# A hybrid decoder layer with retrieved experts: gathers from a small copied index ring with single waits, in place of pairs of gathers that read the full index list

## The chip, the cores and the metric

The kernel runs on one core of a Trainium2 chip. A core has a matrix engine (TensorE, PE in the rows), a vector engine (VectorE, DVE), a scalar engine (ScalarE, ACT), a general engine (GpSimd, POOL) and a queue engine (SyncE, SP). They share the on-chip memory SBUF and run their own instruction lists, held together by semaphores. Row gathers by an index held in SBUF are issued from GpSimd; weights come by SyncE's queue. Both kinds use the core's 16 DMA engines. The metric is the device time of one execution in microseconds; the runs before took 4207.31, 4210.48 and 4226.58 us, median 4210.48.

## What is computed

One decoder layer, for 1024 prompt tokens and 8 sample tokens, in float32, width 1024. It is a projection, a recurrent mixing (RWKV-7) beside a chunked gMLP, an output projection, then the expert stage (PEER) and a gated input embedding. The expert stage is what matters here. Each token chooses 16 of 16,384 experts for each of 8 heads, so 128 experts per token, and each expert is one row of U and one row of V:

```
eidx = jnp.take_along_axis(cand_idx..., ci, axis=-1)        # 128 indices per token
gate = jax.nn.softmax(cv, axis=-1)
def block(args):
    x_b, e_b, g_b = args
    u_rows = jnp.take(U, e_b, axis=0)
    act = jax.nn.gelu(jnp.einsum('tkd,td->tk', u_rows, x_b)...) * g_b
    v_rows = jnp.take(V, e_b, axis=0)
    return jnp.einsum('tk,tkd->td', act.astype(v_rows.dtype), v_rows)
```

Rows of 4 KB, 128 tokens at a time and 128 experts give 2 x 128 gathers of 512 KB per block of tokens. The prompt has 8 blocks, so there are 2048 gathers, 1.07 GB. The 8 sample tokens have a path of their own at the end.

## The kernel before

Tokens lie on the 128 partitions. The work on a block is spread over iterations: in iteration i the front of block i (projection to choice of experts, stages `norm` to `expert`), the expert sums of block i-1 and the tail of block i-2 run together. Each engine plays the same list of stages and inserts one expert step after every so many units of stage weight (`drive`, `STAGE_WEIGHTS`, `SPREAD` = 123 of the 128 steps). Iterations 0 and 1 are written out, 2 to 7 are a loop with a register i, 8 and the tails are written out again.

The expert stage counts 32 units n of 4 experts j. U rows go to `uring`, V rows to `vring`, with 8 slots of 128x1024 each, so two units. Per expert step, VectorE forms the dot product of a U row with the activations `px` (line 1703) and signals `u_used`. ScalarE applies gelu per unit, VectorE multiplies with the gates (line 1684). V rows are then summed: some by VectorE (line 1696, signals `vve_used`), some by TensorE as a product with a diagonal matrix (line 1024, signals `vpe_used`). `PE_SHARE` says how many of the four go to TensorE: 2 in units 0 to 2, 1 in 3 to 8, 3 in 9 to 12, 2 in 13 to 25, all 4 from 26.

GpSimd does nothing but gather. `expert` issues at odd j the pair U(n+1,j-1), U(n+1,j) and then the pair V(n,j-1), V(n,j). One wait ahead of a pair (lines 688 to 700 are the helpers `gather_u` and `gather_v`) covers both slots: the U pair waits until the dot two units back of its second expert is done, the V pair until both sums two units back are. Each gather reads its index from one column of `eidx`, which VectorE fills in two halves: the first four heads at the end of the block's own iteration (signal `topk_done`), the last four as a `late` choice early in the next one (signal `late_done`, awaited ahead of unit 16). Ahead of the first half's write, VectorE waits for TensorE's sums of unit 15 of the block in work, since it overwrites what those gathers read.

Of the kernel before, what the change touches and what calls it, by code (L numbers as in the profile page):

```python
# [34 lines left out]
P = 128  # L35
# [17 lines left out]
NU, NV = 8, 8  # L53
UNIT = 4
# [137 lines left out]
def build(nc, a, outs):  # L192
# [14 lines left out]
    with ctx:  # L207
# [39 lines left out]
        vring = sb("vring", [P, NV, D])  # L247

# [24 lines left out]
        eidx = sb("eidx", [P, HK], U32)  # L273
# [360 lines left out]
        def _(gp):  # L634
# [44 lines left out]
            def expert_rows(n, j):  # L679

                return bass.IndirectOffsetOnAxis(ap=eidx[:, n * UNIT + j:n * UNIT + j + 1], axis=0)

            def gather_u(i, n, j):
                s = n % 2 * UNIT + j
                if j % 2 == 0:
                    wait_pos(gp, sig("u_used"), (i - 1) * HK + n * UNIT + j + 1 - NU + 1)
                    settle(gp)
                gp.indirect_dma_start(uring[:, s, :], None, peer_u, expert_rows(n, j)).then_inc(sig(f"u{s}_full"), 16)  # L688

            def gather_v(i, n, j):  # L690
                s = n % 2 * UNIT + j
                if j % 2 == 0 and (not isinstance(i, int) or i > 1 or n >= 2):
                    old = (n - 2) % UNITS
                    if j in pe_experts(old) or j + 1 in pe_experts(old):
                        gp.wait_ge(sig("vpe_used"), summed(pe_experts, i, n - 2, j + 1))
                        settle(gp)
                    if j in ve_experts(old) or j + 1 in ve_experts(old):
                        gp.wait_ge(sig("vve_used"), summed(ve_experts, i, n - 2, j + 1))
                        settle(gp)
                gp.indirect_dma_start(vring[:, s, :], None, peer_v, expert_rows(n, j)).then_inc(sig(f"v{s}_full"), 16)  # L700

            def expert(i, n, j):

                if n == 0 and j == 0:
                    gp.wait_ge(sig("topk_done"), i)
                    settle(gp)
                    for jj in range(UNIT):
                        gather_u(i, 0, jj)
                if n + 1 < UNITS:
                    if j == 0 and n + 1 == UNITS // 2:  # L710
                        gp.wait_ge(sig("late_done"), i)
                        settle(gp)
                    if j % 2:
                        gather_u(i, n + 1, j - 1)
                        gather_u(i, n + 1, j)
                if j % 2:
                    gather_v(i, n, j - 1)
                    gather_v(i, n, j)
# [1040 lines left out]
```

## Time and profile before

| | |
|---|---|
| median of 3 runs | 4210.48 us |
| profiled execution | 4210.48 us, span 4208.7 us |
| granted TensorE clock, mean | 0.87 |
| busy: TensorE, VectorE, GpSimd, ScalarE | 73%, 73%, 57%, 21% |
| gathers (software queue) | 1082 MB, 68.5% of 16 DMA engines |
| weights and the rest (hardware queue) | 315 MB, 20.5% |
| read from HBM over the span | 332 GB/s |

The engines' shares are averages over stages that differ much, and none is near 100%. In the slices of the span the DMA engines stand at 8 to 9 tenths from the fourth slice on. A block takes about 470 us, so the pattern of busy shares comes back every 4.5 slices. GpSimd's busy time is that of issuing gathers; the short gap after each is not in it.

### The profile page before, as it was taken

The numbers are of one execution on the slowest core, as the hardware profiler recorded it, in microseconds if no ns is written. First come the engines' busy times: TensorE is split into PE (matmuls) and PEld (weight loads), VectorE is DVE, ScalarE is ACT, GpSimd is POOL, SyncE is SP. The second block draws the span as 40 slices with busy tenths as digits, with TensorE's granted clock in tenths as the row PEclk, the third lists the DMA queues.
The fourth block names the chain that finished last, engine by engine and source line by source line (L and its number), as shares of the span: only waits on it lengthen the run. The fifth ranks groups of instructions, "written<-read, shape, count | busy, mean of one in ns | idle before, by whom it ended". The sixth has DMA issues, their size and how long they took to land. (4 is left out here: it accounts for less than half of the span.)

```text
span 4208.7 us, 42465 instructions
## 1 busy us (share of the span) xinstructions
PE 3061.1 (73%) x11794; PEld 1728.6 (41%) x11794; DVE 3065.9 (73%) x6161; ACT 867.3 (21%) x1753; POOL 2406.9 (57%) x2113
## 2 busy tenths in 40 slices
PE   6746787768776787768776787768786787753776
PEld 3742455336532455325532454335542454211431
DVE  2457876779577886879578886779578886788582
ACT  1111212222121212222121211222121211220112
POOL 1016775567556674557556674568556675565541
PEclk8778889889998899879998899889998899886678
DMA  4069899999999899989999899999999899998975
GB/s 158 31 217 389 320 356 379 382 342 354 369 360 401 288 375 359 377 317 361 358 349 403 289 369 360 367 338 352 361 348 402 297 366 380 355 357 306 352 263 196
DMA packets 453887, 1399.77 MB, mean 333 GB/s; under 512 B 44129, under 2 KB 55681, under 8 KB 453650
## 3 DMA queue, kind: packets, MB, share of 16 engines
q0 software_dynamic: 297216, 1082.26, 68.5%
q1 hardware_dynamic: 156434, 314.66, 20.5%
q8 instruction: 110, 1.80, 0.2%
q14 instruction: 127, 1.04, 0.1%
HBM read 1386.84 MB, written 9.93 MB: 332 GB/s over the span
## 5 line engine op out<-in xcount | busy, mean ns | idle before, releaser
L688 POOL DMA_INDIRECT uring<-in_peer_u_dram,eidx x1024 | 1182.1, 1154 | 1074.1 <-issue 573.1
L1024 PE MATMUL peer_acc<-vring,dg 128*128 128x512 f32 x2368 | 1264.0, 679 | 407.9 <-ACT dg L1072 382.5
L700 POOL DMA_INDIRECT vring<-in_peer_v_dram,eidx x1024 | 1195.0, 1167 | 627.5 <-PE peer_acc L1024 319.3
L1703 DVE CUSTOM_DVE_ANT_0 uring<-uring,px 128x1024 f32<-128x1024 f32 x1024 | 1239.7, 1221 | 81.9 <-DMA uring<-in_peer_u_dram,eidx 30.2
L1024 PEld LDWEIGHTS peer_acc<-vring,dg 128*128 128x128 f32 x2368 | 485.0, 216 | 1020.7 <-issue 679.8
L783 PE MATMUL bank<-wbuf,xT 128*128 128x512 f32 (+3 forms) x1440 | 687.7, 624 | 258.8 <-DMA wbuf<-in_w_in_dram 175.6
L1696 DVE SCALAR_TENSOR_TENSOR accv<-vring,pact,accv 128x1024 f32<-128x1024 f32 x424 | 544.5, 1284 | 95.0 <-DMA vring<-in_peer_v_dram,eidx 69.6
L783 PEld LDWEIGHTS bank<-wbuf,xT 128*128 128x128 f32 (+1 forms) x1440 | 271.9, 198 | 669.4 <-issue 297.1
L886 PE MATMUL bank<-xT,wbuf 128*128 128x128 f32 (+1 forms) x2304 | 296.9, 287 | 53.2 <-DMA wbuf<-in_peer_wq_dram 50.8
L886 PEld LDWEIGHTS bank<-xT,wbuf 128*128 128x128 f32 x2304 | 289.1, 207 | 78.1 <-DMA wbuf<-in_peer_wq_dram 63.1
L1072 ACT ACTIVATE dg<-ident,pact 128x128 f32<-128x128 f32 x592 | 201.2, 394 | 542.7 <-DVE pact L1684 539.9
L1072 ACT ACT_TABLE_LOAD x212 | 272.0, 1283 | 20.5 <-DMA z<-in_x_prompt_dram 14.1
L1072 ACT ACTIVATE pg<-ph 128x4 f32<-128x4 f32 x257 | 52.7, 205 | 813.2 <-DVE ph L1703 795.9
L744 PE MATMUL bank<-ident,z 128*128 128x128 f32 (+1 forms) x288 | 51.5, 337 | 194.5 <-ACT z L1072 108.9
L1533 DVE MAX8 sv<-feat 128x8 f32<-128x128 f32 (+1 forms) x144 | 41.7, 289 | 153.5 <-ACT feat L1072 148.5
L744 PEld LDWEIGHTS bank<-ident,z 128*128 128x128 f32 (+1 forms) x288 | 42.1, 183 | 223.1 <-issue 223.1
L1455 DVE TENSOR_TENSOR x<-bank,x 128x512 f32<-128x512 f32 (+1 forms) x18 | 12.4, 690 | 142.2 <-PE bank L783 142.2
L1362 DVE TENSOR_TENSOR xm<-bank,feat 128x512 f32<-128x512 f32 (+1 forms) x32 | 20.0, 624 | 129.5 <-PE bank L822 129.5
L1072 ACT ACTIVATE xm<-bank 128x512 f32<-128x512 f32 (+1 forms) x36 | 19.9, 553 | 408.6 <-PE bank L886 408.6
L1684 DVE TENSOR_TENSOR pact<-pg,pgate 128x4 f32<-128x4 f32 x256 | 40.2, 157 | 76.4 <-ACT pg L1072 76.4
L1072 ACT ACTIVATE uv<-bank 128x512 f32<-128x512 f32 (+4 forms) x61 | 31.4, 528 | 287.4 <-PE bank L783 235.7
L1703 DVE DVE_READ_ACCUMULATOR2_ANT ph<- 128x1 f32 x1024 | 82.1, 80 | 0.0
(285 smaller groups left out, 3292.6 us busy)
## 6 DMA issues: line engine op xcount, KB each, us to landing
wbuf<-in_w_in_dram SPq DMA_DIRECT2D x198, 512.0 KB, 10.7
wbuf<-in_peer_wq_dram SPq DMA_DIRECT2D x144, 512.0 KB, 9.8
wbuf<-in_w_out_dram SPq DMA_DIRECT2D x72, 512.0 KB, 11.2
wbuf<-in_ple_gate_w_dram SPq DMA_DIRECT2D x72, 512.0 KB, 6.9
uring<-in_peer_u_dram,eidx POOLq DMA_INDIRECT x1024, 7.5
vring<-in_peer_v_dram,eidx POOLq DMA_INDIRECT x1024, 7.8
wbuf<-in_ple_w_dram SPq DMA_DIRECT2D x18, 512.0 KB, 7.6
feat<-in_shift_mu_dram SPq DMA_DIRECT2D x9, 896.0 KB, 14.2
```

The source lines that it names most:

```text
L688: gp.indirect_dma_start(uring[:, s, :], None, peer_u, expert_rows(n, j)).then_inc(sig(f"u{s}_full"), 16)
L700: gp.indirect_dma_start(vring[:, s, :], None, peer_v, expert_rows(n, j)).then_inc(sig(f"v{s}_full"), 16)
L744: return nc.tensor.transpose(out, in_, ident[0:n, 0:n])
L783: last = mm(b[0:n, 0:width(name)], xT[:, k, 0:n], w[:, j, :], start=(k == 0), stop=(k == KT - 1))
L886: last = mm(b[:, c * P:c * P + n], w[:, j, c * P:(c + 1) * P], xT[:, k, 0:n], start=(k == 0 and c == 0), stop=(k == KT - 1 and c == 3))
L1024: last = mm(acc[c][:, :], dg[:, n % 2, at, :], vring[:, s, c * 512:(c + 1) * 512], start=(n + at == 0), stop=(n == UNITS - 1 and j == pe_e ...
L1072: return nc.scalar.activation(out, in_, f, **kw)
L1362: has_read(i, f"sh{c}", tt(xm[:, cols], b[:, 0:cols.stop - cols.start], mu[:, cols], ALU.mult))
L1533: link(v.max(val[:, 0:8], s))
L1684: tt(pact[:, n % 2, :], pg[:, n % 2, :], pgate[:, n * UNIT:(n + 1) * UNIT], ALU.mult).then_inc(sig("act_ready"), 1)
L1696: ins = stt(accv[:, :], vring[:, s, :], act_j, accv[:, :], ALU.mult, ALU.add)
L1703: v.tensor_tensor_reduce(out=uring[:, s, :], in0=uring[:, s, :], in1=px[:, :], scale=1.0, scalar=0.0, op0=ALU.mult, op1=ALU.add, accum_out ...
```

## The change

GpSimd gets a ring `idx_c` of four units of indices. `copy_idx` copies the four columns of the next unit from `eidx` to it, ahead of that unit's first gather, and waits for the copy; gathers take their index from there. Ahead of the copy it waits until the unit four back is done with. Gathers are no longer paired: each waits for its own slot, and the order is U(n+1,j), V(n,j) for each j. `eidx` has two halves of 128 columns, by the parity of the block, written and read at an offset that depends on i; VectorE's wait ahead of the first write is gone. The sample block's indices are also written there, which was left out before.

The diff, without its context lines; the remaining helpers are as before:

```
@@ -51,6 +51,7 @@
+NI = 4
@@ -245,6 +246,7 @@
+        idx_c = sb("idx_c", [P, NI, UNIT], U32)
@@ -270,7 +272,7 @@
-        eidx = sb("eidx", [P, HK], U32)
+        eidx = sb("eidx", [P, 2 * HK], U32)
@@ -676,46 +678,54 @@
-            def expert_rows(n, j):
-
-                return bass.IndirectOffsetOnAxis(ap=eidx[:, n * UNIT + j:n * UNIT + j + 1], axis=0)
+            def copy_idx(i, n):
+
+                g = (i - 1) * UNITS + n
+                if not isinstance(i, int) or i > 1 or n >= NI:
+
+                    gp.wait_ge(sig("u_used"), (g - NI + 1) * UNIT)
+                    gp.wait_ge(sig("vpe_used"), summed(pe_experts, i, n - NI))
+                    settle(gp)
+                    gp.wait_ge(sig("vve_used"), summed(ve_experts, i, n - NI))
+                    settle(gp)
+                at = ((i - 1) % 2) * HK + n * UNIT
+                src = eidx[:, at:at + UNIT] if isinstance(i, int) else eidx[:, bass.ds(at, UNIT)]
+                gp.tensor_copy(idx_c[:, n % NI, :], src).then_inc(sig("idx_copied"), 1)
+                gp.wait_ge(sig("idx_copied"), g + 1)
+                settle(gp)
 
             def gather_u(i, n, j):
                 s = n % 2 * UNIT + j
-                if j % 2 == 0:
-                    wait_pos(gp, sig("u_used"), (i - 1) * HK + n * UNIT + j + 1 - NU + 1)
-                    settle(gp)
-                gp.indirect_dma_start(uring[:, s, :], None, peer_u, expert_rows(n, j)).then_inc(sig(f"u{s}_full"), 16)
+                wait_pos(gp, sig("u_used"), (i - 1) * HK + n * UNIT + j - NU + 1)
+                settle(gp)
+                gp.indirect_dma_start(uring[:, s, :], None, peer_u, bass.IndirectOffsetOnAxis(ap=idx_c[:, n % NI, j:j + 1], axis=0)).then_inc(sig(f"u{s}_full"), 16)
 
             def gather_v(i, n, j):
                 s = n % 2 * UNIT + j
-                if j % 2 == 0 and (not isinstance(i, int) or i > 1 or n >= 2):
-                    old = (n - 2) % UNITS
-                    if j in pe_experts(old) or j + 1 in pe_experts(old):
-                        gp.wait_ge(sig("vpe_used"), summed(pe_experts, i, n - 2, j + 1))
-                        settle(gp)
-                    if j in ve_experts(old) or j + 1 in ve_experts(old):
-                        gp.wait_ge(sig("vve_used"), summed(ve_experts, i, n - 2, j + 1))
-                        settle(gp)
-                gp.indirect_dma_start(vring[:, s, :], None, peer_v, expert_rows(n, j)).then_inc(sig(f"v{s}_full"), 16)
+                if not isinstance(i, int) or i > 1 or n >= 2:
+                    if j in pe_experts((n - 2) % UNITS):
+                        gp.wait_ge(sig("vpe_used"), summed(pe_experts, i, n - 2, j))
+                    else:
+                        gp.wait_ge(sig("vve_used"), summed(ve_experts, i, n - 2, j))
+                    settle(gp)
+                gp.indirect_dma_start(vring[:, s, :], None, peer_v, bass.IndirectOffsetOnAxis(ap=idx_c[:, n % NI, j:j + 1], axis=0)).then_inc(sig(f"v{s}_full"), 16)
 
             def expert(i, n, j):
 
                 if n == 0 and j == 0:
                     gp.wait_ge(sig("topk_done"), i)
                     settle(gp)
+                    copy_idx(i, 0)
                     for jj in range(UNIT):
                         gather_u(i, 0, jj)
                 if n + 1 < UNITS:
-                    if j == 0 and n + 1 == UNITS // 2:
-                        gp.wait_ge(sig("late_done"), i)
-                        settle(gp)
-                    if j % 2:
-                        gather_u(i, n + 1, j - 1)
-                        gather_u(i, n + 1, j)
-                if j % 2:
-                    gather_v(i, n, j - 1)
-                    gather_v(i, n, j)
+                    if j == 0:
+                        if n + 1 == UNITS // 2:
+                            gp.wait_ge(sig("late_done"), i)
+                            settle(gp)
+                        copy_idx(i, n + 1)
+                    gather_u(i, n + 1, j)
+                gather_v(i, n, j)
@@ -1513,10 +1523,8 @@
-                if n == P:
-                    if part == 0 and (not isinstance(i, int) or i > 0):
-                        ve.wait_ge(sig("vpe_used"), summed(pe_experts, i, UNITS // 2 - 1))
-                    link(v.tensor_copy(eidx[:, mine], e1[:, mine]))
+                at = (i % 2) * HK + HK // 2 * part
+                link(v.tensor_copy(eidx[0:n, at:at + HK // 2] if isinstance(i, int) else eidx[:, bass.ds(at, HK // 2)], e1[0:n, mine]))
```

GpSimd's order inside the loop, for half a unit (n from 14 on), before. `u_used`, `vpe_used` and `vve_used` are the slot signals; REGISTER_ALU computes the value to wait for.

```order
L329 REGISTER_ALU
L688 DMA uring<-in_peer_u_dram,eidx 128x1024 [waits u_used]
L688 DMA uring<-in_peer_u_dram,eidx 128x1024
L695 REGISTER_ALU
L698 REGISTER_ALU [waits vpe_used]
L700 DMA vring<-in_peer_v_dram,eidx 128x1024 [waits vve_used]
L700 DMA vring<-in_peer_v_dram,eidx 128x1024
```

Two U gathers stand together, then two V gathers; one wait of each kind precedes the pair.

The same place after, from the start of a unit to the second V gather:

```order
L686 REGISTER_ALU
L693 ISA [waits u_used,vpe_used,vve_used]
L693 COPY idx_c<-eidx 128x4
L694 REGISTER_ALU
L331 REGISTER_ALU [waits idx_copied]
L701 DMA uring<-in_peer_u_dram,idx_c 128x1024 [waits u_used]
L707 REGISTER_ALU
L711 DMA vring<-in_peer_v_dram,idx_c 128x1024 [waits vpe_used]
L331 REGISTER_ALU
L701 DMA uring<-in_peer_u_dram,idx_c 128x1024 [waits u_used]
L709 REGISTER_ALU
L711 DMA vring<-in_peer_v_dram,idx_c 128x1024 [waits vve_used]
```

The copy and its wait stand ahead of the first U gather of the unit, once per unit. The second U gather has moved behind the first V gather, and each gather has a wait of its own. The lists of TensorE and ScalarE are the same as before; VectorE's differs in the index casts alone.

## Rows read from the trace of the kernel before

**Rows 1.** The page, part 1: busy us (share of the span) xinstructions.
```profile
PE 3061.1 (73%) x11794; PEld 1728.6 (41%) x11794; DVE 3065.9 (73%) x6161; ACT 867.3 (21%) x1753; POOL 2406.9 (57%) x2113
```

**Rows 2.** The page, part 5: group | busy, mean ns | idle before it and its releasers.
```profile
L688 POOL DMA_INDIRECT uring<-in_peer_u_dram,eidx x1024 | 1182.1, 1154 | 1074.1 <-issue 573.1
...
L700 POOL DMA_INDIRECT vring<-in_peer_v_dram,eidx x1024 | 1195.0, 1167 | 627.5 <-PE peer_acc L1024 319.3
```

**Rows 3.** Windows of block 4: each engine's busy us (xcount), PEclk, DMA share, GB/s.
```profile
2220.00:2280.00 60.00, 43.50 (x84) 16.96 (x83) 57.73 (x115) 10.02 (x19) 37.01 (x32) 0.90 1.03 403
...
2340.00:2400.00 60.00, 48.23 (x194) 26.67 (x192) 54.73 (x89) 21.03 (x40) 44.15 (x36) 0.92 0.81 285
2400.00:2460.00 60.00, 48.62 (x272) 35.88 (x272) 55.98 (x88) 9.67 (x26) 47.51 (x42) 0.91 1.00 372
...
2520.00:2580.00 60.00, 42.96 (x222) 28.28 (x221) 26.80 (x60) 9.06 (x18) 24.24 (x22) 0.97 0.96 359
```

**Rows 4.** The same windows view: first and last of seven alike.
```profile
480.00:540.00 60.00, 51.05 (x272) 36.44 (x271) 57.11 (x90) 8.63 (x24) 47.49 (x41) 0.94 0.97 365
...
3360.00:3420.00 60.00, 51.67 (x315) 39.33 (x314) 56.92 (x88) 11.88 (x30) 47.50 (x42) 1.00 0.99 377
```

**Rows 5.** Groups of GpSimd, 2346 to 2512.
```profile
L688 POOL DMA_INDIRECT uring<-in_peer_u_dram,eidx x56 | 66.9, 1195 | 17.1 <-issue 16.2 <-PE peer_acc L1024 0.9
L700 POOL DMA_INDIRECT vring<-in_peer_v_dram,eidx x56 | 66.5, 1188 | 27.7 <-issue 16.8 <-PE peer_acc L1024 10.9
```

**Rows 6.** Waits of VectorE, 2340 to 2520: us in total, times, longest us.
```profile
DVE accv L1696 <- DMA vring<-in_peer_v_dram,eidx: 4.2, 5, 1.5
...
DVE uring L1703 <- DMA uring<-in_peer_u_dram,eidx: 1.1, 2, 0.6
```

**Rows 7.** The ring of U rows, 2346 to 2512.
```profile
DMA to landing us min/median/max: 5.3/6.4/14.7
```

**Rows 8.** Timeline of GpSimd: start us, us, instruction [idle before it].
```profile
2321.29 1.20 POOL L688 DMA_INDIRECT uring<-in_peer_u_dram,eidx  x1 [11.07 <-DVE ph L1703]
...
2331.56 1.14 POOL L688 DMA_INDIRECT uring<-in_peer_u_dram,eidx  x1 [1.15 <-DVE ph L1703]
...
2345.18 0.94 POOL L700 DMA_INDIRECT vring<-in_peer_v_dram,eidx  x1 [10.94 <-PE peer_acc L1024]
2346.42 0.93 POOL L700 DMA_INDIRECT vring<-in_peer_v_dram,eidx  x1 [0.30 <-issue]
2347.66 1.09 POOL L688 DMA_INDIRECT uring<-in_peer_u_dram,eidx  x1 [0.30 <-issue]
```

**Rows 9.** Timeline of VectorE: dot(9,3) and dot(10,1).
```profile
2319.26 1.21 DVE L1703 CUSTOM_DVE_ANT_0 uring<-uring,px 128x1024 f32<-128x1024 f32 x1
...
2329.53 1.22 DVE L1703 CUSTOM_DVE_ANT_0 uring<-uring,px 128x1024 f32<-128x1024 f32 x1
```

**Rows 10.** Timeline of TensorE at the head of the stretch.
```profile
2339.00 10.52 PE L1024 MATMUL peer_acc<-vring,dg 128*128 128x512 f32 x20
```

**Rows 11.** Timeline of GpSimd at the start: small instructions.
```profile
7.63 0.10 POOL L660 MEMSET chunk_of<- 128x2 f32 x1
7.80 0.44 POOL L644 TENSOR_SCALAR_AFFINE_SELECT chunk_of<-chunk_of 128x1 f32<-128x1 f32 x2
...
16.61 0.14 POOL L674 IOTA iota_i<- 128x16 int32 x1
```

**Rows 12.** Waits of TensorE, 2340 to 2520.
```profile
PE bank L744 <- DVE z L1449: 10.2, 1, 10.2
```

**Rows 13.** Groups of VectorE, 2346 to 2512.
```profile
L1703 DVE CUSTOM_DVE_ANT_0 uring<-uring,px 128x1024 f32<-128x1024 f32 x54 | 65.6, 1221 | 1.9 <-DMA uring<-in_peer_u_dram,eidx 1.1 <-DVE feat L1383 0.2 <-DVE feat L1446 0.2
L1696 DVE SCALAR_TENSOR_TENSOR accv<-vring,pact,accv 128x1024 f32<-128x1024 f32 x25 | 32.1, 1282 | 4.2 <-DMA vring<-in_peer_v_dram,eidx 4.2
```

**Rows 14.** Waits of VectorE over the whole run.
```profile
DVE accv L1696 <- DMA vring<-in_peer_v_dram,eidx: 69.6, 36, 4.4
...
DVE uring L1703 <- DMA uring<-in_peer_u_dram,eidx: 30.2, 28, 5.9
```

## The prediction

> **Names.** A block is 128 tokens; its expert stage has 32 units of 4 experts. U(n,j) and V(n,j) are the two row gathers of expert j of unit n, dot(n,j) is VectorE's product of U(n,j) with the activations, and a sum is the accumulation of V(n,j), on VectorE or TensorE.
>
> **What bounds the kernel now.** I read the busy times first, then the gather groups, then the stretches of one block, then who waits inside the longest busy stretch. Busy times name no single bound: TensorE and VectorE are both at 73%, GpSimd at 57% [rows 1]. GpSimd's figure hides its gaps: 2048 gathers cost 1154 and 1167 ns each, and of its idle time 573 and 292 us are "issue" [rows 2], of which 266 us are the wait for the first block. What is truly spare is its wait for free ring slots: 488.8 us on the dots and 319.3 us on TensorE's sums [rows 2].
>
> The stretches show how uneven a block is. While the late choice runs (2220 to 2280) the transfers are saturated, 403 GB/s at share 1.03, and VectorE is busy 57.7 of 60 us. From 2340 the transfers fall to 285 GB/s, yet GpSimd is busy 44 and 47.5 us of 60; with 36 and 42 gathers at 0.30 us of gap this is all of its time [rows 3]. Later, near 2520, it is busy 24 us and waits again. The same fully used windows stand 7 times in the run, one per block; the first and the last are shown [rows 4].
>
> Within one of them, 2346 to 2512, GpSimd runs 112 gathers with no wait over 0.3 us: the 10.9 us that this view gives as TensorE's ended at the window's start, at 2345.18 [rows 5, 8]. That is 14 units at 11.9 us each, by the window's length (166 / 14) as by 8 x (1.19 + 0.30) us. VectorE is close behind as consumer: in 2340 to 2520 it waits for landings 4.2 us (V) and 1.1 us (U), at 7 points [rows 6], and a gather lands 6.4 us after its issue at the median [rows 7]. So the rings, 8 slots deep, are nearly drained there. GpSimd's issue rate is on the path in this stretch, with next to no margin, and has slack everywhere else.
>
> **The change, part by part.**
>
> (a) One copy of 128x4 indices per unit on GpSimd, 256 in all, with a wait for its end ahead of the next gather. Nothing of this form is in the trace, so I bound it. Its duration: a memset of 128x2 took 0.10 us, an iota of 128x16 0.14, two affine selects of 128x1 0.44, that is 0.19 to 0.22 each [rows 11]. I take 0.15. The gap ahead of it: 0.07 us between the memset and the select linked to it (7.63 + 0.10 to 7.80) [rows 11] up to the 0.30 us ahead of gathers [rows 8]; I take 0.15. The gap behind it: the next gather may start only after a semaphore. If that costs no more than a linked step, it is the usual 0.30. The other end is a gather whose slot was just freed: dot(9,3) ended at 2319.26 + 1.21 = 2320.47 and the gather began at 2321.29, 0.82 us later; dot(10,1) ended at 2330.75, its gather began at 2331.56, 0.81 later [rows 8, 9]. These are nearest in kind (a wait that is really waited for, then a gather), so I take 0.80. From the sum goes the usual 0.30 gap that stood there anyway: 0.15 + 0.15 + 0.80 - 0.30 = **0.8 us per unit**. Low end 0.07 + 0.10 + 0.30 - 0.30, 0.2; high end 0.30 + 0.22 + 0.82 - 0.30, 1.0.
>
> (b) The waits ahead of the copy (dots and sums up to three units back) cost no time: each was already implied by the waits of the gathers ahead of it in GpSimd's order, since the slot of V(n-1,3) needed the sums of unit n-3. What stands behind the copy is the whole gather queue.
>
> (c) Twice as many slot waits, with one register instruction each. I cost them at nothing: the gap ahead of a gather is 0.30 us both for one without a wait (2346.42) and for one with it (2347.66) [rows 8], so the sequencer does this work under the 0.94 us of the gather before. If that cover failed, 4 more waits a unit would add to the 0.8 us; I put that into the range.
>
> (d) Single waits in place of pairs, and the order U V U V in place of U U V V. A slot is refilled one dot earlier, but only where GpSimd waits anyway. At the head of the full stretch it was held at V(11,0) until the sums of (9,0) and (9,1) were done. TensorE ran 20 matmuls in 10.52 us there, 2.1 us per expert of 4 [rows 10]; waiting for (9,0) alone ends 2.1 us earlier, but U(12,1), formerly issued ahead of the wait, now comes behind it, 1.24 us. The head gains 0.9 us.
>
> (e) The second half of the index buffer and VectorE's wait that it removes: that wait is for sums of unit 15 and stands at the block's end, where they are long done. Nothing. The two added casts on 8 rows, in the sample block, are smaller than one of the 1.22 us dots between which they stand [rows 13].
>
> (f) At a block's start the copy stands between the finished choice and the first gather, which VectorE soon needs: 0.8 us x 8 = 6 us.
>
> **The sum.** VectorE's last waits for landings in the stretch come near unit 22, ten copies after the head (units 13 to 22): 10 x 0.8 = 8.0 us late, less 0.9 at the head, less 1.0 for a queue that drains faster and for points with a little spare: 6.1 us. Does it reach the block's end? TensorE waits 10.2 us for VectorE's z at the end of the stretch [rows 12], and after it VectorE and TensorE take turns, so most of it does; but VectorE also has waits on the other engines inside it that can shrink. I take 0.8: 4.9 us a block, 34 us in 7 blocks. With 6 us of (f), and 4 us back for gathers issued earlier elsewhere, **+36 us**. The profiled execution took 4210.48 us (span 4208.7, 1.8 around it), which is also the median of the three runs, so I predict 4246 us. What is late next in the stretch is VectorE's dot, then the masks and products that stand behind it in its order.
>
> **The rivals.**
>
> *The port.* The stretch's dots read two SBUF operands for 1.22 us, 54 of them, and 25 accumulations for 1.28 us: 65.6 + 32.1 = 98 of 166 us [rows 13]. If the copy cannot start under such an instruction, it waits half of one, 0.62 us, in 0.59 of cases, more with the 0.69 us ones: +0.4, or 1.2 us per unit. Then 12 - 1.9 = 10.1, x 0.8 x 7 = 57, + 10 - 4: +63, **4273**. The Trainium skill, SBUF, in its part on practical consequences of the ports, says that a VectorE instruction with two SBUF inputs contends with a GpSimd instruction that reads SBUF. No row of this trace shows it, since no GpSimd instruction that reads SBUF this way runs beside a dot. For the case speaks that gathers under a busy VectorE are longer (44.15 us for 36 against 24.24 for 22 [rows 3]); against it that this excess is 0.2 us and not 0.6.
>
> *Absorbed.* If the gathers' excess over 0.94 us (1.19 mean) were back-pressure of the transfers, the copy would only fill it; or the copy costs 0.3 us. With 0.3: 3.0 - 1.9 = 1.1, x 0.8 x 7 = 6, + 2.4 - 4: +4, **4215**. Against back-pressure: the gathers are longest (44.15 us for 36) where the share is 0.81, and shorter (24.24 for 22) at 0.96 [rows 3].
>
> *Finer waits win.* It decides the sign if the copy is below about 0.3 us. GpSimd spends 808 us waiting for slots; VectorE still waits 69.6 + 30.2 us for landings [rows 2, 14], about 63 us of it outside the full stretches (100 - 7 x 5.3), most of it where the choice ends and the weights of the next projection compete. If a refill one step earlier removes half of those waits, and the copy is hidden: -32 + 4 = -28, **4183**. Against: it happens behind the saturated window [rows 3], where an earlier issue only lengthens the queue.
>
> That the index buffer's doubling lets the next block start earlier is no rival: the gathers still wait for the end of the choice.
>
> **Chances.** The forecast 0.45, with an own range of 4226 to 4268; the port 0.17; absorbed 0.26; finer waits 0.12. A measurement tells about 0.5%, 21 us, from no change. A twentieth of the chance lies in the forecast's lower end, so: slower 0.58, same 0.30, faster 0.12. The range of 4193 to 4292 holds the first three cases, with the full 10.1 us a block arriving in the port case, and leaves out most of the last.
>
> **What the changed profile would show.** A row of 256 copies near 0.15 us; the idle time ahead of the U gathers that follow them about 0.8 us, against 0.30 for the others; in the full stretch 12.7 us per unit in place of 11.9, transfers a little less used, and VectorE's waits for landings up from 5.3 us to 10 or more a block; the waits on dots and on TensorE's sums down from 808 us in total. Copies of 0.5 us or more would speak for the port. The forecast is wrong if the gap behind the copy is near 0.3 us, if VectorE's waits for landings don't grow, or if they grow and the block's length stays, because TensorE was the later one.

## The result, and the profile after

| | before | after |
|---|---|---|
| median | 4214.71 us (4 runs) | 4335.99 us (4 runs, 4325.5 to 4348.64) |
| ratio, 95% interval | 1 | 1.0286 (1.0248 to 1.0324) |
| profiled execution | 4210.48 us, span 4208.7 | 4334.66 us, span 4332.9 |
| granted TensorE clock, mean | 0.87 | 0.857 |

The change costs 121 us. Forecast were 36, and 4292 was the upper end of the range: the direction was right, the size was wrong by a factor of more than three.

The page of the kernel after, parts 1 and 5 (columns as in [rows 1, 2]):

```profile
PE 3125.1 (72%) x11794; PEld 1765.5 (41%) x11794; DVE 3078.1 (71%) x6163; ACT 866.0 (20%) x1753; POOL 2508.4 (58%) x2369
...
L711 POOL DMA_INDIRECT vring<-in_peer_v_dram,idx_c x1024 | 1169.8, 1142 | 844.1 <-PE peer_acc L1034 467.8
...
L701 POOL DMA_INDIRECT uring<-in_peer_u_dram,idx_c x1024 | 1193.1, 1165 | 599.2 <-issue 224.0
...
L693 POOL COPY idx_c<-eidx 128x4 uint32 (+1 forms) x256 | 115.4, 451 | 282.9 <-DVEq L1298 261.3
```

Against [rows 1, 2] the engines' work has hardly moved. GpSimd has 101.5 us more: the copies take 115.4, and the gathers 14 less than before. So the loss is waiting. (TensorE is busy 64 us longer, at the lower granted clock, but VectorE waits no longer for it: 487 us in all against 494.) The waits of VectorE over the whole run after (engine, tile, line, what it waited for: us in total, times, longest), which answer to [rows 14]:

```profile
DVE uring L1711 <- DMA uring<-in_peer_u_dram,idx_c: 153.7, 112, 6.3
DVE uring L1711 <- DMA proj_s<-pa: 50.3, 7, 8.7
DVE accv L1704 <- DMA vring<-in_peer_v_dram,idx_c: 49.4, 82, 2.3
```

Before, the waits for landed rows were 69.6 (V) and 30.2 us (U). Now they are 49.4 and 153.7: 103 us more, and they have changed sides, from V to U. The second line is another kind of wait: `proj_s` is scratch in HBM to which SyncE's queue stores the last row of a block's projection `pa`, and VectorE awaits that store ahead of the next stage, once a block. Before, it stood at

```profile
DVE uring L1703 <- DMA proj_s<-pa: 18.5, 7, 3.9
```

With these 32 us more and small gains elsewhere, VectorE's waits are 111 us longer, of the span's 124.

Next I looked where in a block it falls. I took the start of every dot in both traces, from the first dot of the block on, and averaged over blocks 2 to 6 (the first block is 0):

| dot | 48 | 64 | 72 | 80 | 88 | 96 | 127 |
|---|---|---|---|---|---|---|---|
| after, us later than before | 1.5 | 4.0 | 4.7 | 8.5 | 14.3 | 15.5 | 15.9 |

Four dots are one unit. Nearly all of the loss arises in units 12 to 22, and none of it is given back later: 15.4 us a block at the start of the next one. Seven such blocks would be 108 us. The seven distances between the blocks' first dots in fact grew by 5.2, 34.9, 12.8, 13.1, 14.6, 16.3 and 20.2 us, 117 in all; why block 1, the first one of the loop, lost more than twice the mean is not settled (it was 27 us late at dot 88 and 39 at dot 96).

Units 12 to 22 are the stretch that GpSimd's issue fills. Windows of the same stretch of block 4 after (columns as in [rows 3]):

```profile
2400.00:2460.00 60.00, 46.92 (x170) 24.34 (x168) 49.47 (x82) 22.22 (x42) 41.76 (x34) 0.87 0.75 254
2460.00:2520.00 60.00, 50.62 (x251) 36.87 (x251) 53.83 (x83) 7.91 (x21) 45.39 (x43) 0.83 0.92 333
2520.00:2580.00 60.00, 48.17 (x307) 35.80 (x305) 43.99 (x77) 9.93 (x22) 46.29 (x41) 0.94 0.88 306
```

and, to compare with the last of these, the third window of the stretch before, which follows the two in [rows 3]:

```profile
2460.00:2520.00 60.00, 48.11 (x285) 34.01 (x286) 45.51 (x80) 11.23 (x25) 45.84 (x40) 0.89 0.99 369
```

Where the second window of such a stretch had 1.00 of the transfers and 56 us of VectorE before, it now has 0.92 and 53.8. In the third, GpSimd is as full as ever, 46.3 us with 41 gathers and copies and their gaps. Over all three, VectorE got 147 us of work done in place of 156. GpSimd's groups in the same stretch, 2400 to 2590, against [rows 5]:

```profile
L701 POOL DMA_INDIRECT uring<-in_peer_u_dram,idx_c x55 | 68.9, 1253 | 25.7 <-issue 13.2 <-POOL idx_c L693 10.6 <-PE peer_acc L1034 1.9
L711 POOL DMA_INDIRECT vring<-in_peer_v_dram,idx_c x55 | 65.8, 1197 | 26.5 <-issue 16.5 <-PE peer_acc L1034 10.0
L693 POOL COPY idx_c<-eidx 128x4 uint32 x13 | 7.3, 558 | 0.0
```

Busy and idle time add up to 194 us; without the 11.9 us waited for TensorE and for 110 gathers, that is 13.75 units, it is 13.3 us per unit, where [rows 5] gave 11.9. The copy is 0.56 us here, the gap behind it 0.97 (10.6 us, 11 times), so 0.56 + 0.97 - 0.30 = 1.23 us. Over all 256 copies it is 0.45 + 0.97 - 0.30 = 1.12.

VectorE's waits in that stretch, against 4.2 and 1.1 us in [rows 6]:

```profile
DVE uring L1711 <- DMA uring<-in_peer_u_dram,idx_c: 15.1, 10, 3.8
DVE accv L1704 <- DMA vring<-in_peer_v_dram,idx_c: 4.2, 8, 1.2
```

And one copy with what surrounds it, in the timeline of GpSimd (start us, us, instruction, idle before it):

```profile
2439.61 4.80 POOL L711 DMA_INDIRECT vring<-in_peer_v_dram,idx_c  x1 [0.31 <-issue]
2444.71 0.98 POOL L701 DMA_INDIRECT uring<-in_peer_u_dram,idx_c  x1 [0.30 <-issue]
2446.00 0.94 POOL L711 DMA_INDIRECT vring<-in_peer_v_dram,idx_c  x1 [0.30 <-issue]
2446.94 0.20 POOL L693 COPY idx_c<-eidx 128x4 uint32 x1
2448.10 0.96 POOL L701 DMA_INDIRECT uring<-in_peer_u_dram,idx_c  x1 [0.97 <-POOL idx_c L693]
...
2460.65 0.56 POOL L693 COPY idx_c<-eidx 128x4 uint32 x1
```

Read it for three things. There is no gap ahead of a copy. Behind it stand 0.97 us, not 0.30. And two copies of the same four columns take 0.20 and 0.56 us. VectorE at those two moments:

```profile
2446.02 0.08 DVE L1711 DVE_READ_ACCUMULATOR2_ANT ph<- 128x1 f32 x1
2449.95 1.22 DVE L1711 CUSTOM_DVE_ANT_0 uring<-uring,px 128x1024 f32<-128x1024 f32 x1 [3.84 <-DMA uring<-in_peer_u_dram,idx_c]
...
2460.47 0.69 DVE L1588 TENSOR_TENSOR xT<-xm,m_level 128x512 f32<-128x512 f32 x1
```

At the first copy VectorE stood idle, waiting for a U row that had been issued at 2444.71. At the second it ran a product of two SBUF tiles until 2461.16, and the copy ended at 2461.21.

### The profile page after: what moved, and what is told of

The parts are those of the page before. It is cut to its first block, busy times and chain, and to the rows that moved or that the text cites. A ratio compares the mean times of both kernels' runs of the same rounds, so it can differ in the third digit from the quotient of the medians.

```text
span 4332.9 us, 45282 instructions
## 1 busy us (share of the span) xinstructions
PE 3125.1 (72%) x11794; PEld 1765.5 (41%) x11794; DVE 3078.1 (71%) x6163; ACT 866.0 (20%) x1753; POOL 2508.4 (58%) x2369
## 3 DMA queue, kind: packets, MB, share of 16 engines
q14 instruction: 153, 1.25, 0.1%
## 4 chain that ended last, share of the span: by engine, by line
PE 28%; DVE 25%; DMA 20%; issue 15%; POOL 8%; ACT 3%; POOLq 0%; SPq 0%; DVEq 0%; PEld 0%; ACTq 0%; PEldq 0%
PE peer_acc L1034 9%; DMA wbuf<-in_w_in_dram 9%; PE bank L793 5%; DVE uring L1711 5%; POOL vring L711 4%; POOL uring L701 4%; DMA wbuf<-in_peer_wq_dram 3%; DMA wbuf<-in_w_out_dram 3%; PE bank L896 3%; DVE accv L1704 2%; DMA vring<-in_peer_v_dram,idx_c 2%; DMA uring<-in_peer_u_dram,idx_c 1%; DVE feat L1543 1%; PE bank L754 1%; PE bank L1011 1%
## 5 line engine op out<-in xcount | busy, mean ns | idle before, releaser
L711 POOL DMA_INDIRECT vring<-in_peer_v_dram,idx_c x1024 | 1169.8, 1142 | 844.1 <-PE peer_acc L1034 467.8
L701 POOL DMA_INDIRECT uring<-in_peer_u_dram,idx_c x1024 | 1193.1, 1165 | 599.2 <-issue 224.0
L1711 DVE CUSTOM_DVE_ANT_0 uring<-uring,px 128x1024 f32<-128x1024 f32 x1024 | 1241.4, 1222 | 237.5 <-DMA uring<-in_peer_u_dram,idx_c 153.7
L1704 DVE SCALAR_TENSOR_TENSOR accv<-vring,pact,accv 128x1024 f32<-128x1024 f32 x424 | 544.9, 1285 | 64.6 <-DMA vring<-in_peer_v_dram,idx_c 49.4
L693 POOL COPY idx_c<-eidx 128x4 uint32 (+1 forms) x256 | 115.4, 451 | 282.9 <-DVEq L1298 261.3
L1082 ACT ACT_TABLE_LOAD x212 | 272.0, 1283 | 22.2 <-DMA z<-in_x_prompt_dram 15.9
```

The lines of the kernel that those rows point to most:

```text
L693: gp.tensor_copy(idx_c[:, n % NI, :], src).then_inc(sig("idx_copied"), 1)
L701: gp.indirect_dma_start(uring[:, s, :], None, peer_u, bass.IndirectOffsetOnAxis(ap=idx_c[:, n % NI, j:j + 1], axis=0)).then_inc(sig(f"u{s} ...
L711: gp.indirect_dma_start(vring[:, s, :], None, peer_v, bass.IndirectOffsetOnAxis(ap=idx_c[:, n % NI, j:j + 1], axis=0)).then_inc(sig(f"v{s} ...
L1082: return nc.scalar.activation(out, in_, f, **kw)
L1704: ins = stt(accv[:, :], vring[:, s, :], act_j, accv[:, :], ALU.mult, ALU.add)
L1711: v.tensor_tensor_reduce(out=uring[:, s, :], in0=uring[:, s, :], in1=px[:, :], scale=1.0, scalar=0.0, op0=ALU.mult, op1=ALU.add, accum_out ...
```

## The experiments

The experiments ran in three groups, each beside the kernel before on the same chip, but each group on another chip; the medians of the kernel before were 4220.28 us (the first four experiments below), 4209.71 (the copy one unit ahead, single waits in the old order, the weights at 0.85 before) and 4216.29 (the weights at 0.70 before and at 0.85 in the changed kernel). So the ratios are compared, not the times: "us" below is the ratio, less 1, times 4215. The diffs against the changed kernel (or against the one before, where said) leave out what repeats.

### The copy alone, in pairs

The changed kernel with the gathers of before: pairs, one wait per pair, U U V V. Index ring, copy and double index buffer stay.

```
                 if n + 1 < UNITS:
...
-                    gather_u(i, n + 1, j)
-                gather_v(i, n, j)
+                    if j % 2:
+                        gather_u(i, n + 1, j - 1)
+                        gather_u(i, n + 1, j)
+                if j % 2:
+                    gather_v(i, n, j - 1)
+                    gather_v(i, n, j)
```

> The copy alone: the copy per unit, its waits and the doubled index buffer as in the changed kernel, but gathers in pairs again (one wait of each kind ahead of a pair, order U U V V). Rate theory (each microsecond that GpSimd spends more per unit in its fully used stretch is paid once per unit there; in the changed kernel the copy takes 0.45 and the gap behind it 0.97, less the usual 0.30, 1.12 us a unit): nearly all of the loss is here, 4310 to 4340 us, copy and gap as in the changed kernel. Order theory (single waits put a U gather behind the wait of a V gather, and this costs as much as the copy): 4260 to 4285 us.

Measured: 4299.95 us, ratio 1.0172 (1.0145 to 1.0199), +72 us. Waits of VectorE:

```profile
DVE accv L1715 <- DMA vring<-in_peer_v_dram,idx_c: 143.3, 82, 4.5
DVE uring L1722 <- DMA uring<-in_peer_u_dram,idx_c: 64.4, 71, 5.9
DVE uring L1722 <- DMA proj_s<-pa: 12.7, 7, 3.1
```

The time is between the two forecasts, in neither. The copy takes 481 ns in the mean here, so 0.48 + 0.97 - 0.30 = 1.15 us per unit, and by itself makes about 60% of the loss. The waits for landings grow here as much as in the changed kernel (208 us against 203), but on the V side, as before. What is missing is the 38 us of the longer wait for `proj_s`.

### Single waits and the order U V U V, without the copy

Against the changed kernel: no `copy_idx`, gathers read `eidx[:, n * UNIT + j]`, `eidx` with 128 columns and VectorE's old wait.

```
-            def copy_idx(i, n):
...
+                return bass.IndirectOffsetOnAxis(ap=eidx[:, n * UNIT + j:n * UNIT + j + 1], axis=0)
...
-                        copy_idx(i, n + 1)
```

> The order alone: every gather waits for its own slot, order U V U V, no copy, single index buffer. Rate theory: within 15 us of the kernel before, 4200 to 4225 us, GpSimd at 11.9 us per unit in its full stretch and the gap ahead of gathers still 0.30 us. Order theory: 4250 to 4280 us, with VectorE waiting for U rows rather than V rows. Finer-waits theory: 4170 to 4195 us.

Measured: 4230.77 us, ratio 1.0020 (0.9996 to 1.0044), +8 us, no change that can be told: within the 15 us of the rate theory (the time itself lies above its range, as the kernel before was slower too in that group), though the wait for U rows that the order theory asked for is there. The waits:

```profile
DVE uring L1697 <- DMA uring<-in_peer_u_dram,eidx: 55.4, 47, 5.9
DVE uring L1697 <- DMA proj_s<-pa: 48.9, 7, 8.4
DVE accv L1690 <- DMA vring<-in_peer_v_dram,eidx: 36.3, 40, 4.5
```

Alone, the finer waits neither win nor lose. But the shift from V to U and the longer wait for `proj_s` are both there, so they belong to the order, not to the copy. And 8 + 72 is not 121: the two parts together cost some 40 us more than each for itself.

### A memset in place of the copy

The kernel before, with a memset of 128x4 and a wait for its end where the copy stood; the gathers read `eidx`.

```
+                gp.memset(idx_c[:, n % NI, :], 0).then_inc(sig("idx_copied"), 1)
+                gp.wait_ge(sig("idx_copied"), (i - 1) * UNITS + n + 1)
+                settle(gp)
```

> The kernel before, with one small memset (128x4, read by nobody) per unit on GpSimd where the copy stood, and the same wait for its end; gathers read the index list directly, so nothing is left out. Port theory (the copy's 0.45 us is 0.2 of work and 0.25 of waiting for the read port that VectorE's two-operand instructions hold): the memset takes 0.10 us, with no long ones. The gap behind is 0.97 us as after the copy, if it belongs to the wait and not to the copy. Rate theory: 0.10 + 0.97 - 0.30 = 0.77 us a unit, 0.69 of the copy's, so +75 to +95 us, 4285 to 4310 us. If the memset is also 0.3 to 0.5 us long, port theory falls.

Measured: 4273.28 us, ratio 1.0118 (1.0092 to 1.0143), +50 us. GpSimd's group of the memset, and its wait behind it:

```profile
L687 POOL MEMSET idx_c<- 128x4 uint32 x256 | 31.4, 123 | 269.7 <-DVEq L1299 261.7 <-issue 7.9
...
POOL uring L696 <- POOL idx_c L687: 143.8, 151, 1.0
```

The gap is 0.97 us with the median of all 256, as behind the copy. The instruction is 0.12 us. So a step that moves nothing that anyone needs, and is waited for, costs 0.12 + 0.97 - 0.30 = 0.79 us a unit and 50 us in the run. That is less than the 75 to 95 us expected here, which took the loss for proportional to the copy's in the changed kernel. It is the price per unit that I had forecast before the result, with an interval of 39 to 60 us where I had 36 for it.

The difference between the two is what the prediction's rival called the port: whether a GpSimd instruction reads SBUF while VectorE runs one with two SBUF operands. The tiles of both (duration in ns, min/median/max), first the copy of the kernel after:

```profile
L693 POOL COPY idx_c<-eidx x256: 183/362/2273, 278.5 to 4179.9; 128x4 uint32 x96, 128x4 uint32<-128x4 uint32 x32
```

and the memset of this one:

```profile
L687 POOL MEMSET idx_c<- x256: 102/121/664, 279.0 to 4119.9; 128x4 uint32 x128
```

I laid each against what VectorE ran at its start or within 0.06 us of it. Of the 256 copies, some 60 began beside an idle VectorE and took 0.197 us in the mean. 160 began under an instruction with two SBUF operands and took 0.60 us, and some 150 of these ended 0.03 to 0.05 us after it. The memsets took 0.12 us in both cases. So a copy, which reads SBUF, waits for the end of such an instruction, and a memset does not. The Trainium skill, SBUF — State Buffer, in its practical consequences, says just that: such a VectorE instruction contends with a GpSimd instruction that reads SBUF, "not with one that only writes it". The runs agree, with these numbers. The dots themselves are not lengthened (1222 ns, before 1221 [rows 13]).

The gathers wait in the same way, and the trace of the kernel before shows it. Of its 2034 gathers under 3 us, 766 took more than 1.0 us, 1.47 in the mean, and 757 of these ended 0.80 to 0.82 us after the end of a VectorE instruction with two SBUF operands. The 898 gathers with none of these running 0.1 us after their start took 0.945 us. A pair from the start of the stretch:

```profile
2349.91 1.22 DVE L1703 CUSTOM_DVE_ANT_0 uring<-uring,px 128x1024 f32<-128x1024 f32 x1
2350.39 1.55 POOL L700 DMA_INDIRECT vring<-in_peer_v_dram,eidx  x1 [0.30 <-issue]
```

The dot ends at 2351.13, the gather 0.81 us later. So the 0.2 us by which the mean gather exceeds 0.94 is a wait of 0.53 us in more than a third of them, 402 us in the run. That it is the read of the index that waits is a reading, not a run.

### One long copy for the tight stretch

The changed kernel, with the indices of units 12 to 23 copied in one piece of 128x48 ahead of unit 12 (for which the late choice is awaited there), and nothing copied in the stretch. The ring holds all 32 units here.

```
-NI = 4
+NI = 32
+LONG = range(12, 24)
...
+                if n in LONG and n != LONG[0]:
+                    return
...
-                        if n + 1 == UNITS // 2:
+                        if n + 1 == LONG[0]:
```

> The changed kernel, but the indices of units 12 to 23 are copied in one copy of 128x48 when unit 12 is due, where GpSimd has waits anyway; the other 20 units are copied one by one as before (21 copies a block in place of 32). Rate theory, by place: nearly all of the loss goes, since copies outside the full stretch are covered by waits for slots: 4215 to 4240 us. Rival (every copy costs the same wherever it stands, 121 us over 32 a block): 21/32 of the loss stays, 4290 to 4300 us.

Measured: 4239.01 us, ratio 1.0032 (1.0011 to 1.0053), +13 us. GpSimd's group of copies, and what U gathers waited behind them:

```profile
L700 POOL COPY idx_c<-eidx 128x4 uint32 (+3 forms) x168 | 70.4, 419 | 286.0 <-DVEq L1305 265.6 <-DVE ph L1718 19.7
...
POOL uring L708 <- POOL idx_c L700: 130.2, 137, 1.0
```

The time is in the range of the rate theory. 160 of 256 copies are still there, with their gaps, and cost next to nothing; so do the doubled index buffer and the new order, which this kernel has too. The 96 in units 12 to 23 held 108 of the 121 us, 1.1 us each. This shows the place, and it is the version of the change to use if the copies are wanted, at the price of a ring as long as the block.

### The copy one unit ahead

The copy of the unit after next is issued, and the older one waited for, which has long ended. With `NI` = 8; once in U V U V, once in pairs.

```
-                        copy_idx(i, n + 1)
+                        if n + 2 < UNITS:
+                            copy_idx(i, n + 2)
+                        copied(i, n + 1)
```

> The changed kernel, but each unit's indices are copied one unit earlier than needed (index ring of 8 units), so the wait for the copy's end is met when the gather comes. Theory that the 0.97 us behind the copy is the price of waiting for an instruction that has just run: the gap falls to 0.30 us and the added time per unit from 1.12 to 0.45 us; by the slope seen with the copy and the memset alone (63 us of time per us and unit) that takes 42 us off: 4285 to 4305 us. Rival (the gap follows any copy, or is the register work of the slot waits behind it): gap still near 0.97, 4325 to 4345 us.

> The copy alone with gathers in pairs and old order, but copied one unit ahead. With a gap of 0.30 us behind the copy the added time is the copy's own 0.45 to 0.50 us a unit: by the slope of 63 us per us and unit +28 to +32, 4240 to 4255 us. If the gap stays: 4290 to 4305 us.

Measured: 4256.23 us, ratio 1.0138 (1.0093 to 1.0182), +58 us in U V U V; 4253.79 us, ratio 1.0097 (1.0072 to 1.0121), +41 us in pairs. From the pairs, the group of the copies and the wait behind them:

```profile
L693 POOL COPY idx_c<-eidx 128x4 uint32 (+1 forms) x256 | 113.3, 444 | 273.7 <-DVEq L1316 264.3 <-DVE ph L1729 4.2 <-issue 4.1
...
POOL uring L709 <- POOL idx_c L693: 10.7, 46, 0.9
```

The first is below the 4285 to 4305 us expected; the second is in its range, but 41 us over the kernel before where 28 to 32 were expected. The copy takes as long as ever, the wait for it has gone from 189.6 us (the same pairs, without the unit ahead) to 10.7, and the gap behind it is now 0.16 us at the median. So a unit pays 0.44 + 0.16 - 0.30 = 0.30 us. The wait behind the copy was thus worth 72 - 41 = 31 us in pairs and 121 - 58 = 63 us in U V U V. What the pairs still lose, 41 us for 0.30 us a unit, is more than that time explains by the measure of the other runs (see what stays open).

### Single waits in the old order

The changed kernel with U U V V, but a wait for each gather.

> The changed kernel with its copy and its single waits, but in the old order U U V V. It asks where the 41 us come from by which copy and new order together (121) exceed the copy alone (72 to 80) and the order alone (8). Position theory (in U V U V every second U row is issued one gather later, behind a V gather and its wait, and once the lead is used up VectorE waits for it): this kernel is like the copy in pairs, 4290 to 4305 us, and VectorE's waits for U rows fall from 154 us to 60 to 80. Wait theory (eight semaphore waits a unit cost GpSimd time once it is out of slack): like the changed kernel, 4325 to 4345 us.

Measured: 4302.78 us, ratio 1.021 (1.0179 to 1.024), +88 us. The waits:

```profile
DVE accv L1708 <- DMA vring<-in_peer_v_dram,idx_c: 136.2, 79, 6.8
DVE uring L1715 <- DMA uring<-in_peer_u_dram,idx_c: 50.6, 53, 5.7
DVE uring L1715 <- DMA proj_s<-pa: 27.3, 7, 5.1
```

Against the copy in pairs it is 16 us more, but the two intervals overlap, so the doubled waits are not shown to cost anything: the position theory holds, by the time and by the wait for U rows (50.6 us, even less than expected). Against the changed kernel it is 32 us less (1.024 and 1.0248 are the ends that face each other): that is the order. With the copy a unit ahead the same two orders lie 17 us apart (58 and 41) and their intervals overlap. With U U V V VectorE waits for V, with U V U V for U, as without the copy. In U V U V the second U gather of a pair is issued one gather, about 1.5 us, later, and its dot is what VectorE comes to next. The lead of the gathers over their dots fits this. From the start of a U gather to the start of its dot it was 8.1 to 11.3 us before (means of units 14 to 22 in blocks 1 to 6) and is 6.0 to 8.0 us after, while a row needs 6.2 us at the median to land. With lead to spare the order is free; with none, it isn't.

### Relieving the stretch

If the loss falls where GpSimd's issue has no margin, then an earlier start into the stretch must help, with the copy and without. The planner hands out dots by the stages' weights. I set those of the stages in the stretch to 0.85 and then to 0.70 of their value in the kernel before, and to 0.85 in the changed kernel; nothing else differs.

```
-    "lora_add": 22, "kk": 34, "gmlp": 36, "key": 26, "bonus": 38, "kk_norm": 30, "cum": 18, "hats": 26, "masked_v": 28,
-    "h_turn": 42, "h_products": 32, "h_TT": 38, "h_TI": 42, "h_merge": 48, "h_update": 18, "h_update5": 8, "h_solve": 28,
...
+    "lora_add": 19, "kk": 29, "gmlp": 31, "key": 22, "bonus": 32, "kk_norm": 26, "cum": 18, "hats": 22, "masked_v": 24,
+    "h_turn": 36, "h_products": 27, "h_TT": 32, "h_TI": 36, "h_merge": 41, "h_update": 15, "h_update5": 7, "h_solve": 24,
```

> The kernel before, with the stage weights of the full stretch (lora_add to h_Y) lowered by 15%, so that about 15% fewer expert steps, and gathers, fall into it and more elsewhere. If GpSimd's rate in the stretch bounds the block with VectorE close behind, the stretch gets shorter and the rest of the block takes the steps in its waits: 4170 to 4205 us. Rival: the rest of the block is held by the DMA engines (share 0.95 to 1.03), so the steps cost as much there: 4205 to 4240 us, or more if units pile up in the choice.

> The kernel before with the planner's weights of the GpSimd-heavy stages' VectorE work at 0.70 of their old value instead of 0.85 (as in e8_weights). Nothing is computed differently; only the order in which dots and stage work are handed out moves. If e8_weights gained because GpSimd got its slots earlier in units 12 to 23 of each block, a second step of the same size gives again up to 25 us (4155 to 4180). If the gain of e8_weights was one lucky order, or the first step already used up what there was, it lands between 4180 and 4215, or above the kernel before where dots now stand ahead of stage work that the end of the block waits for.

> The changed kernel with the planner's weights at 0.85, as in e8_weights. My theory (the cost falls where the gathers of units 12 to 23 have lost their lead over the dots, 1.1 to 1.4 us a unit there) says that the full stretch is bound by GpSimd's own row of instructions: then freeing its slots earlier gives it back time ahead of the stretch, and the loss against the same kernel without the copies (e8_weights, 4183) shrinks from 121 us to 40 to 80 us, so 4225 to 4265. The rival, that the loss is GpSimd's whole added time whatever the order of the dots, gives the same 110 to 130 us: 4290 to 4315.

Measured, the kernel before at 0.85: 4182.99 us, ratio 0.9936 (0.9912 to 0.996), 27 us faster than the kernel before and the best version of all. At 0.70: 4210.21 us, ratio 0.9980 (0.9957 to 1.0003), no gain. The changed kernel at 0.85: 4250.25 us, ratio 1.0073 (1.0044 to 1.0102), +31 us. The waits of VectorE in the last one:

```profile
DVE uring L1711 <- DMA uring<-in_peer_u_dram,idx_c: 130.8, 94, 5.7
DVE accv L1704 <- DMA vring<-in_peer_v_dram,idx_c: 32.3, 53, 2.0
```

With the same weights the change costs 58 us (from -27 to +31) instead of 121. All three times are in a range that was expected, the one at 0.70 in that for one lucky order or a step already used up, which it does not tell apart. In the kernel before at 0.85 the dots are 13.8 us ahead at dot 40, and 4.9 us of that are left at the block's end: the lead is built before the stretch and used up in it. It is a lead of the dots, since other work of VectorE now stands behind them. In the changed kernel at 0.85 they are 12.5 us ahead at dot 40 and 5.6 us late at the end. From unit 12 to unit 24 the change adds 10.0 us a block at these weights, and 17.5 at the old ones (by the starts of the V gathers, blocks 2 to 6). The wait for `proj_s` is gone from both; the reweighting moved it, and part of the gain may come from that. So the cost of the same GpSimd work depends on the order of VectorE's work, which fits a stretch that is bound by issue and a rest that is not. The rival, that GpSimd's added time is lost whatever the order, falls. That 0.70 gives the gain back shows that 0.85 isn't the start of a slope: at dot 88 the dots are 11.8 us late there.

## Why the prediction was wrong, and where it was right

**Place and kind: right.** GpSimd's issue bounds the stretch and is spare elsewhere. Dots fall behind in units 12 to 22, the stretch's VectorE waits rose from 5.3 to 19.3 us, waits on ring slots fell, and copies outside cost nearly nothing (the grouped copy). GpSimd's waits show the fall for TensorE and the dots together: 808 us before, 709 after, with the 17 us ahead of copies.

**Step (a), the copy: the failed step, first part.** The 0.8 us per unit were 1.12 over all and 1.23 in the stretch, so a unit took 13.3 us there and not 12.7. By terms: the copy was 0.45 (0.56 in the stretch) where I took 0.15; the gap ahead of it was 0 where I took 0.15; the gap behind it was 0.97 where I took 0.80. The first is the port, which I had given as a rival with 0.17: it predicted +0.4 us on the copy and 1.2 us per unit, and the stretch has +0.36 (0.56 against 0.20 beside an idle VectorE) and 1.23. I had written that no row of the trace shows it, and held against it that gathers beside a busy VectorE lengthen by 0.2 us only. Both were wrong. 757 gathers of the kernel before ended at a fixed 0.80 to 0.82 us behind such an instruction, and [rows 8] has one: the gather at 2347.66 took 1.09 us because of the dot that ended at 2347.93. The 0.2 us were a mean over gathers that met one (0.53 us more) and gathers that did not. The two windows that I set against each other, 36 gathers in 44.15 us and 22 in 24.24, differ chiefly by one gather of 3.57 us in the first; without it they are at 1.16 and 1.10 us. And the memset of [rows 11], from which I took the copy's length, doesn't read at all.

**The sum: the failed step, second part.** Even with the port, I would have said +63. Three factors above it were too kind. I let 10 of the copies count; with the gathers also longer (1.25 and 1.20 us in the stretch against 1.19), the twelve units 12 to 23 took 162.3 us in place of 144.8 by the starts of their V gathers, 17.5 us more, and 15.4 of them arrive. I credited 1.9 us a block for the head and for spare points, which did not come: without the copy, the dots are 2.5 us late at dot 48, not 0.9 early. And I let 0.8 of the delay reach the block's end, where 15.4 of 17.5 us do, 0.88: VectorE's inner waits on other engines did not give way. 12 x 1.46 x 0.88 x 7 is 108 us; this is worked out from the measured block and so agrees with it by construction, and it leaves out the extra loss of block 1. That the sum had an error of its own, apart from the price of the copy, is shown by the memset: at 0.79 us a unit, the price that I had taken, and in pairs, it cost 50 us and not 36.

**Steps (b) and (e): held.** Only 16.8 us in 4 waits stand ahead of the copy on VectorE. The doubled index buffer was not tried alone, but the kernel with one long copy has it and costs 13 us in all.

**Steps (c) and (d): right alone, wrong in company.** Doubled waits and U V U V together cost 8 us, within what can be told from nothing. With the copy and its wait present, the order costs 32 us. I had judged it only by when slots come free, not by which row VectorE needs next once the lead is gone.

**Step (f): too large.** I took 6 us for the block starts. From the last dot of a block to the first of the next the kernel after needs 0.5 us less than before.

**What stays open.** By the pairs, the cost per us added to a unit is 50 / 0.79 = 63 for the memset and 72 / 1.15 = 63 for the copy, but 41 / 0.30 = 137 for the copy ahead; its interval, 30 to 51 us, does not reach the 19 us that 63 would give. In its trace VectorE waits for landings as long as before (67.9 and 35.1 us), but 21 us longer for TensorE at the tile `xm` and 14 us longer for the gates, and TensorE 14 us longer for V rows. Why is not settled. The place is known: its dots lose nothing in the stretch (3.0 us late at dot 48, 2.9 at dot 96), so what it still costs arises ahead of the stretch and behind it, and the measure of 63, taken from kernels that lose in the stretch, does not bear on it. Not settled either are the 34.9 us of block 1 and the growth of the `proj_s` wait, which comes with U V U V and goes with the weights at 0.85. Deeper rings for the rows, which would give the stretch more lead, were not tried.

## What to carry to other kernels

Where an engine's busy time and its gaps fill a stretch without a wait, price every instruction added there with its handshake and multiply by the units of the whole stretch, with no credit for slack found elsewhere; then move it out, group it, or issue it a step early. Where a trace lacks an operation, take as its nearest row one that reads and writes the same memory, not one of the same size, and look at its single instances beside what the other engines run: a mean of 0.2 us can be 0.5 us in some and nothing in the others. Two edits that cost nothing and 72 us apart can cost 121 together, if the first spends its lead on what the second needs.

## What the runs showed of the hardware that was not expected

- The gap ahead of an indirect gather is 0.30 us behind another gather, 0.16 us behind a copy that nobody waits for, and 0.97 us behind a GpSimd instruction that it waits for (the median of 256, for copy and memset alike). The handshake costs more than either instruction.
- A GpSimd copy of 128x4 takes 0.19 to 0.20 us beside an idle VectorE. Under a VectorE instruction with two SBUF operands it ends 0.04 us after that one; the longest, 2.27 us, lay under two in a row. Seven of the eight of 128x48 took 0.23 to 0.60 us, and one 2.32; the two of 0.23 and 0.24 met no such instruction. Its length is not its size.
- An indirect gather waits for such an instruction too. It takes 0.94 us if it meets none, and otherwise ends 0.81 us after it (757 of the 766 gathers over 1.0 us in the kernel before). In the same kernel, 215 gathers had such an instruction begin in their first 0.1 us, and none of them was lengthened.
- In each of the first seven blocks one gather takes 3.6 to 8.3 us instead of 0.94. In the six blocks of the loop it is always the same one of GpSimd's list: the 116th of 256 before, the 114th after (the 4.80 us at 2439.61 above). All the kernels have it, though not all at the same place in each block (the 129th with the weights at 0.70), near the start of the tight stretch, where it eats lead. Most blocks have a second one of some 3.5 us at the 182nd to 186th. In the loop of the kernels before and after, an 8 KB transfer of the kind that the profile calls instruction begins during each of the first kind, 1.5 to 3.5 us after its start, but during none of the second. What they are is not settled.
